# Spreading the depthwise convolution's GLUs and taps over more periods of a hand-written schedule on eight cores

## The chip, the cores and the metric

One Trainium2 chip, all eight of its cores, one launch. The metric is the time on the device of the slowest core, in microseconds. Each core does one half of the prompt of one of four batches (1024 tokens) and 16 of the 128 samples (8 tokens each); the cores exchange nothing.

## The reference

One layer of a hybrid decoder. Cut to its three groups:

```
proj = x @ w_in                       # 2048 -> 6672
# conv group (512 channels = 4 blocks of 128)
u  = glu_a * sigmoid(glu_b)
hc = causal depthwise conv, width 31, of u     # prompt: zeros before; samples: state_conv before
out_conv = silu(layer_norm(hc + conv_b)) * silu(conv_gate)
# deltanet group (8 heads x 128): conv of width 4 + silu on q, k, v, l2 norm of q and k,
# gated delta rule over the tokens, rms norm, silu gate
# memory group (4 heads x 128): attention over 256 memory tokens, silu gate
y = layer_norm(alpha * x + [out_conv, out_dn, out_mem] @ w_out)
```

The states (last 30 rows of u, last 3 rows of q, k and v, the delta state) and the memory's keys and values are outputs, too.

## The kernel before

The phase that is changed projects the input and runs the deltanet; the output projection and the memory attention follow in a second phase. The first phase is an order written out by hand. It has 20 periods, b = -2 to 17, of 24 steps, j = 0 to 23; slot(b, j) = 24(b+2)+j. All engines go through the same slots in the same order, each with its own list of what it does in a slot, and meet through semaphores alone. An engine never goes ahead in its list past a wait, so a wait holds up everything behind it on that engine.

In a period these run beside each other:

- **The input projection** of step n = b+2, in chunks (n, x, j) of 16 matmuls with 343 to 471 columns into PSUM banks 0 and 1. n = 0 to 7 are the eight heads of the first half of the prompt (keys and values only, x = 0, 1: 96 matmuls a period); n = 8 to 15 are the heads of the core's own tokens (keys, values, queries, gate: 192 matmuls); n = 16 are gates, n = 17 the memory's keys and values. So periods up to b = 5 are light in projection, b = 6 to 14 heavy. Each chunk is then convolved (width 4): ScalarE takes the first tap out of PSUM (line 927), VectorE adds three (line 1196), ScalarE applies SiLU (line 961), GpSimd squares (line 1355).
- **The head's preparation** of step n = b+1 (`a_step`, table `A_AT`): N at j = 0 (norms; VectorE ends it with line 1142, GpSimd takes it up in lines 1313 and 1314), D (decays; GpSimd lines 1320 and 1323), T (transposes; VectorE line 1080), G, Aq, Qt, L0 to L5 (a doubling series; GpSimd's first term Y0, line 1338, is needed by PE in L1), W, X.
- **The token loop** (`hop`): two heads at a time in two lanes, one of three steps of a tile in each slot: PE (lines 660, 675, 681), VectorE (lines 1098 and 1107), ScalarE (lines 938 and 943). For own tokens an output stage follows (ScalarE line 1020, GpSimd line 1389, VectorE lines 1256 and 1263).
- **The conv group**, block c = 0 to 3. Its GLU comes in three pieces (c, jj), each 16 matmuls with the gate weights and 16 with the others, 394 columns, in bank 4 (line 731; table C_MM), between them a tanh on ScalarE (line 1008, C_SG), at the end a product on VectorE (lines 1229 and 1234, C_GLU). The product goes to ubuf (own tokens, 1054 columns) and usamp (samples). Then 31 **own taps** on VectorE, each one instruction over 1024 columns in float32 (line 1248, the first one line 1245), and 31 **sample taps** on GpSimd, each two instructions over 128 columns (lines 1375 and 1377, the first line 1372), in the slots of C_TAP; GpSimd does in slot s+1 what the table has for s.

With one ubuf, block c+1's GLU can be written only after block c's taps. Block c starts in slot 62 + 52c: its GLU takes 24 slots, its own and sample taps the next 34 (block 3: own taps 85 slots, sample taps 28). In slots: GLUs 62-85, 114-137, 166-189, 218-241; own taps 87-120, 139-172, 191-224, 243-327; sample taps the same, the last 243-270.

SyncE issues in order, for each block: the outputs of the last rows (`conv_out`, after the block's GLU), for c = 2 then 24 small copies of decay rows (line 575; they wait for the step D of n = 7, in slot 193), then, after the block's sample taps (s_ctap), the load of the next block's history of samples (line 577), which the first sample tap of that block waits for (s_chist). The third GLU piece of block c waits for s_ctap of block c-1, as it writes usamp.

Weights come in blocks of 128 columns, 512 KB, into four places; `RING` is the order for each place, and GpSimd issues the next load of a place (`load_w`, line 210) when the last matmul that reads it is done. Up to n = 9 the projection uses two places and the GLUs the other two.

Of the kernel before, what the change touches and what calls it, by code (L numbers as in the profile page):

```python
# [7 lines left out]
F32 = mybir.dt.float32  # L8
BF = mybir.dt.bfloat16
# [44 lines left out]
def build_nc():  # L54
# [48 lines left out]


    RING = [[] for _ in range(4)]
    for n in range(10):
        for x in range(2 if n < 8 else 4):
            RING[2 + x if n == 1 else x % 2].append(("P", n, x))
    for c in range(4):
        for x in range(2):  # L110
            RING[2 + x].append(("C", c, x))
    for n in range(10, 17):
        for x in range(4):
            RING[x].append(("P", n, x))
    for x0 in (0, 2):
# [38 lines left out]
    with ExitStack() as es:  # L154
# [120 lines left out]
        onb = [sb(dl2, [128, 2, 128], BF) for _ in range(2)]  # L275
        sqj = [sb(dl2, [128, 128], BF) for _ in range(2)]
        kT = [sb(dl2, [128, 1024], BF) for _ in range(4)]
        qT = [sb(dl2, [128, 1024], BF) for _ in range(4)]
        trs = qT[2][0:64, 0:768].rearrange("p (r n) -> p r n", n=128)
        utap = qT[3][:, 0:256].bitcast(F32).rearrange("p (s l) -> p s l", l=8)  # L280
        vT = [sb(dl2, [128, 1024], BF) for _ in range(2)]
        accs = sb(dl2, [128, 684])
        acc = [accs[:, 342 * i:342 * i + 342] for i in range(2)]
# [74 lines left out]
        for c in range(4):  # L360
            for j in range(3):
                for i in range(6):
                    todo = []
                    for q in range(32 * i // 6, 32 * (i + 1) // 6):
                        x = 1 - q // 16
                        if not todo or todo[-1][0] != x:
                            todo.append([x, q % 16, q % 16])
                        todo[-1][2] = q % 16
                    C_MM[C0[c] + 8 * j + i + i // 3] = [(c, j, x, k0, k1) for x, k0, k1 in todo]
                C_SG[C0[c] + 8 * j + 3] = (c, j)  # L370
                C_GLU[C0[c] + 8 * j + 7] = (c, j)
            n_own, n_samp = (34, 34) if c < 3 else (85, 28)
            for i in range(n_own):
                own_t = range(31 * i // n_own, 31 * (i + 1) // n_own)
                samp_t = range(31 * i // n_samp, 31 * (i + 1) // n_samp) if i < n_samp else ()
                C_TAP[C0[c] + 25 + i] = (c, list(own_t), list(samp_t))

        def slot(b, j):
            return 24 * (b + 2) + j
# [92 lines left out]
        def pair_no(n, p):  # L472
            return 4 * ((n - 8) // 2) + p + 1
# [71 lines left out]
        with nc.Block() as block:  # L545
            @block.sync
            def _(e):
# [13 lines left out]

                def conv_out(c):
                    e.wait_ge(s_glu, 3 * c + 3)
                    e.dma_start(out=oconv_p[c], in_=ubuf[:, 1024:1054]).then_inc(s_up, 16)
                    e.dma_start(out=oconv_new[c].rearrange("p (s l) -> p s l", l=8), in_=usamp[:, :, 30:38]).then_inc(s_un, 16)

                for c in range(3):
# [292 lines left out]
            def _(e):  # L860
# [30 lines left out]
                for b in range(-2, 18):  # L891
                    for j in range(24):
# [52 lines left out]
                        for c in P_END.get(prev(b, j, 3), []):  # L945
                            n, x, jj = c
                            if x == 3 or n >= 16:
                                continue
                            h, w = n % 8, CH3[jj][1]
                            dst = (kT[n % 4], vT[n % 2], qT[n % 4])[x]  # L950
                            e.wait_ge(s_cv, CONVN[c])
                            if jj == 0 and x == 0 and n >= 4:

                                e.wait_ge(s_kq[n % 2], kq_no(n - 4, 7))
                            if jj == 0 and x == 2 and n == 10:
                                e.wait_ge(s_rows2, 16 * 24)
                            if jj == 0 and x == 2 and n == 11:
                                e.wait_ge(s_ctap, 4)
                            if jj == 0 and x == 1 and n >= 2:
                                e.wait_ge(s_aPE, A_PE[n - 2, "T"])  # L960
                            e.activation(out=dst[:, 342 * jj:342 * jj + w], in_=acc[CONVN[c] % 2][:, 0:w], func=AF.Silu).then_inc(s_sil, 1)  # L961
# [61 lines left out]
            def _(e):  # L1023
# [59 lines left out]
                for b in range(-2, 18):  # L1083
                    for j in range(24):
# [68 lines left out]
                            e.tensor_tensor(out=P0[:].rearrange("p t n -> p (t n)"), in0=ps[:, 512 * 5:512 * 7], in1=decC[:].rearrange("p t n -> p (t n)"), op=ALU.mult).then_inc(s_aD, 1)  # L1153
                        elif what == "Aq":
                            e.wait_ge(s_aPE, A_PE[n, "Aq"])
                            if n == 9:
                                o.wait()
                                e.wait_ge(s_glu, 12)
# [60 lines left out]
                        if slot(b, j) in C_GLU:  # L1219
# [6 lines left out]
                            if jj == 2 and c:  # L1226
                                e.wait_ge(s_ctap, c)
                            if jj < 2:
                                e.tensor_tensor(out=ubuf[:, c0:c0 + w], in0=psb[4][:, 0:w], in1=sgt[:, 0:w], op=ALU.mult).then_inc(s_glu, 1)  # L1229
                            else:  # L1230
                                if c:
                                    e.wait_ge(s_up, 16 * c)
                                    e.wait_ge(s_un, 16 * c)
                                o.inc(e.tensor_tensor(out=ubuf[:, 788:1054], in0=psb[4][:, 0:266], in1=sgt[:, 0:266], op=ALU.mult))
                                e.tensor_tensor(out=usamp[:, :, 30:38], in0=psb[4][:, 266:394].rearrange("p (s l) -> p s l", l=8),
                                                in1=sgt[:, 266:394].rearrange("p (s l) -> p s l", l=8), op=ALU.mult).then_inc(s_glu, 1)
                        if slot(b, j) in C_TAP:
                            c, own_t, samp_t = C_TAP[slot(b, j)]
                            hv = hc[:, c, 0:1024]
                            for q in own_t:  # L1240
                                cw = pv[:, PV_CW + 31 * c + q:PV_CW + 31 * c + q + 1]
                                src = ubuf[:, q:1024 + q]
                                if q == 0:
                                    e.wait_ge(s_glu, 3 * c + 3)
                                    o.inc(e.tensor_scalar(out=hv, in0=src, scalar1=cw, scalar2=pv[:, PV_CB + c:PV_CB + c + 1], op0=ALU.mult, op1=ALU.add))
# [28 lines left out]
            def _(e):  # L1274
# [14 lines left out]
                for b in range(-2, 18):  # L1289
                    for j in range(24):  # L1290
# [71 lines left out]
                                n_sqr += 1  # L1362

                        if slot(b, j) - 1 in C_TAP:
                            c, own_t, samp_t = C_TAP[slot(b, j) - 1]
                            hs = hc[:, c, 1024:1152].rearrange("p (s l) -> p s l", l=8)
                            for q in samp_t:
                                cw = pv[:, PV_CW + 31 * c + q:PV_CW + 31 * c + q + 1]
                                if q == 0:
                                    e.wait_ge(s_glu, 3 * c + 3)  # L1370
# [807 lines left out]
```

## Time and profile before

| | us |
|---|---|
| median of 3 runs | 1343.38 |
| lowest, highest | 1340.74, 1412.34 |
| the profiled execution | 1348.57 |
| its span on the slowest core (7) | 1347.0 |
| spans of the eight cores | 1329.0 to 1347.0 |
| PE busy on core 7 | 1074.6 (80%) |
| VectorE busy | 845.4 (63%) |
| ScalarE busy | 600.8 (45%) |
| GpSimd busy | 591.6 (44%) |

The span is from the first to the last instruction of a core. Busy times are unions of an engine's instructions; waits, register work and the issue of DMAs are not in them. Shares over the whole span are means over phases with different limits, so the rows below are taken by stretches.

### The profile page before, as it was taken

Reading aid. Unit: us, or ns where it says so; the run is one execution under the profiler, and the core shown is the slowest. Engines: PE = TensorE matmul, PEld = TensorE weight load, DVE = VectorE, ACT = ScalarE, POOL = GpSimd, SP = SyncE. Lnnn points to the kernel's source line nnn. Section 1 sums busy time; section 2 is a strip of 40 time slices with the busy share of each in tenths; the row PEclk is TensorE's granted clock in tenths of the full one; section 3 lists DMA queues with packets and bytes.
Section 4 is the critical chain, followed back from the end, with each engine's and each line's share of the span. In section 5 each row is a group of like instructions: output and inputs, shape, how many; then the busy total and the mean of one; then the engine's idle time right before and its main releaser. Section 6 shows DMA issues by size and latency. Waiting matters only on the chain. (4 is left out here: it accounts for less than half of the span.)

```text
span 1347.0 us, 33114 instructions; the slowest of 8 cores (1329.0 to 1347.0 us)
## 1 busy us (share of the span) xinstructions
PE 1074.6 (80%) x11252; PEld 640.2 (48%) x11252; DVE 845.4 (63%) x1593; ACT 600.8 (45%) x1420; POOL 591.6 (44%) x629
## 2 busy tenths in 40 slices
PE   1677996797779788978788899999866788499994
PEld 0445553454446455645455555555643445244442
DVE  0244448967975898486788867664541464457777
ACT  0343553453435344444455555655442455323333
POOL 2032147865882966278342423424311001346653
PEclk9787898798789899999899999999987899699998
DMA  9991131032114112422132221422465848967772
GB/s 139 156 139 18 18 65 17 18 49 42 18 24 67 33 33 40 67 42 37 33 55 38 41 49 33 84 52 34 80 115 93 144 88 156 195 203 231 242 227 115
DMA packets 56067, 112.18 MB, mean 83 GB/s; under 512 B 21072, under 2 KB 35792, under 8 KB 53072
## 3 DMA queue, kind: packets, MB, share of 16 engines
q0 software_dynamic: 23712, 66.79, 30.6%
q1 hardware_dynamic: 32192, 43.28, 10.9%
q8 instruction: 95, 1.56, 0.5%
q14 instruction: 68, 0.56, 0.1%
HBM read 156.38 MB, written 21.07 MB: 132 GB/s over the span
## 5 line engine op out<-in xcount | busy, mean ns | idle before, releaser
L713 PE MATMUL ps<-t 128*128 128x345 bf16 (+3 forms) x2496 | 496.8, 343 | 59.2 <-DMA t<-xp 35.3
L713 PEld LDWEIGHTS ps<-t 128*128 128x128 bf16 x2496 | 233.8, 103 | 204.2 <-issue 68.6
L1196 DVE SCALAR_TENSOR_TENSOR t<-ps,t 128x342 f32<-128x342 f32 (+1 forms) x360 | 204.8, 569 | 97.2 <-ACT t L927 81.2
L1248 DVE SCALAR_TENSOR_TENSOR t<-t 128x1024 f32<-128x1024 f32 x120 | 166.5, 1388 | 5.0
L210 POOL DMA_DIRECT2D t<-w_blk x76 | 45.1, 593 | 258.2 <-PE ps L713 154.9
L1660 PE MATMUL ps<-t 128*128 128x512 bf16 x576 | 133.4, 387 | 3.7 <-DVE t L1845 3.7
L1355 POOL TENSOR_TENSOR t<-t 128x342 bf16<-128x342 bf16 (+1 forms) x72 | 58.9, 819 | 157.1 <-ACT t L961 140.2
L1375 POOL TENSOR_SCALAR t<-t 128x128 f32<-128x128 f32 x120 | 109.3, 911 | 12.6 <-POOL t L1377 10.3
L1176 DVE TENSOR_TENSOR t<-ps,t 128x512 bf16<-128x512 f32 x85 | 58.7, 690 | 75.7 <-PE ps L829 73.9
L927 ACT ACTIVATE t<-ps,t 128x342 f32<-128x342 f32 (+1 forms) x120 | 66.1, 551 | 86.5 <-PE ps L713 86.0
L943 ACT CAST t<-t 128x128 bf16<-128x128 f32 x128 | 38.6, 301 | 142.5 <-DVE t L1107 115.9
L1377 POOL TENSOR_TENSOR t<-t 128x128 f32<-128x128 f32 x120 | 82.8, 690 | 18.1 <-POOL t L1375 0.4
L1660 PEld LDWEIGHTS ps<-t 128*128 128x128 bf16 x576 | 54.6, 99 | 70.3 <-issue 9.5
L961 ACT ACTIVATE t<-t 128x342 bf16<-128x342 f32 (+1 forms) x120 | 59.0, 491 | 59.7 <-DVE t L1196 59.3
L660 PE MATMUL ps<-t 128*128 128x128 bf16 x120 | 27.8, 232 | 69.4 <-ACT t L943 69.1
L731 PE MATMUL ps<-t 128*128 128x394 bf16 x384 | 78.7, 338 | 2.2 <-DVE t L1229 2.2
L228 PE MATMUL ps<-t 128*128 128x384 bf16 x384 | 70.5, 339 | 5.4 <-PEq L545 5.4
L1107 DVE SCALAR_TENSOR_TENSOR t<-t,ps 128x128 f32<-128x128 f32 x120 | 40.9, 340 | 43.6 <-PE ps L685 28.2
L1080 DVE TENSOR_TENSOR t<-ps,t 128x1024 bf16<-128x1024 bf16 x34 | 41.4, 1217 | 35.2 <-PE ps L782 18.4
L1389 POOL TENSOR_TENSOR t<-t 128x2 f32<-128x2 f32 x32 | 22.3, 701 | 77.0 <-DVE t L1256 77.0
L228 PEld LDWEIGHTS ps<-t 128*128 128x128 bf16 x384 | 38.6, 102 | 36.4 <-issue 14.7
L1338 POOL TENSOR_TENSOR t<-t 64x512 bf16<-64x512 bf16 x34 | 44.4, 1307 | 24.5 <-DVE t L1153 21.2
(254 smaller groups left out, 2042.6 us busy)
## 6 DMA issues: line engine op xcount, KB each, us to landing
t<-w_blk POOLq DMA_DIRECT2D x76, 512.0 KB, 5.5
t<-xres SPq DMA_DIRECT2D x18, 512.0 KB, 5.3
t<-sdelta SPq DMA_DIRECT2D x16, 512.0 KB, 6.5
odelta_s<-t SPq DMA_DIRECT2D x16, 512.0 KB, 4.0
y<-t SPq DMA_DIRECT2D x8, 1024.0 KB, 4.7
t<-w_out POOLq DMA_DIRECT2D x3, 2048.0 KB, 27.8
t<-xo POOLq DMA_DIRECT2D x2, 2364.0 KB, 68.4
t<-ck POOLq DMA_DIRECT2D x4, 1024.0 KB, 9.2
```

Of the source, the lines that this page charges most:

```text
L228: ins = e.matmul(out=psb[bank][:, 0:n], lhsT=wt(w)[:, k, :], rhs=xO[:, k, c0:c0 + n], start=k == 0, stop=k == 15)
L713: ins = e.matmul(out=psb[ci % 2][:, 0:n_], lhsT=wt(w)[:, k, :], rhs=m[:, k, c0:c0 + n_], start=k == 0, stop=k == 15)
L731: ins = e.matmul(out=psb[4][:, 0:w], lhsT=wt(("C", c, x))[:, k, :], rhs=xO[:, k, c0:c0 + w], start=k == 0, stop=k == 15)
L927: e.activation(out=acc[CONVN[c] % 2][:, 0:w], in_=bk[:, 3:3 + w], func=AF.Copy, scale=pv[:, PV_QW + 4 * fc + 3:PV_QW + 4 * fc + 4]).then_i ...
L961: e.activation(out=dst[:, 342 * jj:342 * jj + w], in_=acc[CONVN[c] % 2][:, 0:w], func=AF.Silu).then_inc(s_sil, 1)
L1176: e.tensor_tensor(out=Yn[:].rearrange("p t n -> p (t n)"), in0=psb[7], in1=Yb[(k - 1) % 2][:].rearrange("p t n -> p (t n)"), op=ALU.add).t ...
L1196: ins = e.scalar_tensor_tensor(out=av[:, 0:w], in0=bk[:, q:q + w], scalar=pv[:, PV_QW + 4 * fc + q:PV_QW + 4 * fc + q + 1], in1=av[:, 0:w] ...
L1248: o.inc(e.scalar_tensor_tensor(out=hv, in0=src, scalar=cw, in1=hv, op0=ALU.mult, op1=ALU.add))
L1355: e.tensor_tensor(out=dst[:, a0:a0 + w], in0=q[:, a0:a0 + w], in1=q[:, a0:a0 + w], op=ALU.mult).then_inc(s_sqr, 1)
L1375: o.inc(e.tensor_scalar(out=utap[:], in0=usamp[:, :, q:q + 8], scalar1=cw, scalar2=None, op0=ALU.mult))
L1377: ins = e.tensor_tensor(out=hs, in0=hs, in1=utap[:], op=ALU.add)
L1660: ins = e.matmul(out=psb[OB[u]][:], lhsT=mixT[:, k, 128 * ti:128 * ti + 128], rhs=wo[k // 4][:, k % 4, 512 * nb:512 * nb + 512], start=k = ...
```

## The change

- The GLUs stand in tables of their own: block c starts in slot s0 and each of its pieces takes w slots, (62, 8), (88, 13), (128, 12), (166, 10). They are over in slots 85, 125, 163 and 195.
- The own taps run in slots 86-138, 139-190, 191-249, 250-394, the sample taps in 86-119, 127-160, 165-192, 196-229.
- As a GLU is now written while the taps of the block before still read theirs, u has three places: ubuf for blocks 0 and 3, the region of the fourth block's result (hc[:, 3]) for block 1, and the last part of the query buffers (qall) for block 2. trs and utap, which lay in the query buffers, move to aq[0] and osb[1]. Some waits move with them.
- The projection's n = 9 uses all four places for weights.

```
-    for n in range(10):
+    for n in range(9):
         for x in range(2 if n < 8 else 4):
             RING[2 + x if n == 1 else x % 2].append(("P", n, x))
...
-    for n in range(10, 17):
+    for n in range(9, 17):
...
-        qT = [sb(dl2, [128, 1024], BF) for _ in range(4)]
-        trs = qT[2][0:64, 0:768].rearrange("p (r n) -> p r n", n=128)
-        utap = qT[3][:, 0:256].bitcast(F32).rearrange("p (s l) -> p s l", l=8)
+        qall = sb(dl2, [128, 4160], BF)
+        qT = [qall[:, 1024 * i:1024 * i + 1024] for i in range(4)]
+        trs = aq[0][0:64, 0:6, :]
+        utap = osb[1][:, 0, :].rearrange("p (s l) -> p s l", l=8)
+        U = [ubuf, hc[:, 3, 0:1054], qall[:, 2048:2048 + 2108].bitcast(F32), ubuf]
...
-        C0 = [62 + 52 * c for c in range(4)]
+        GLU = [(62, 8), (88, 13), (128, 12), (166, 10)]
+        OWN_TAPS = [(86, 139), (139, 191), (191, 250), (250, 395)]
+        SAMP_TAPS = [(86, 120), (127, 161), (165, 193), (196, 230)]
...
+            s0, w = GLU[c]
+            n_mm = w // 2 - 1
             for j in range(3):
+                for i in range(2 * n_mm):
+                    x, i0 = 1 - i // n_mm, i % n_mm
+                    C_MM[s0 + w * j + i + i // n_mm] = [(c, j, x, 16 * i0 // n_mm, 16 * (i0 + 1) // n_mm - 1)]
+                C_SG[s0 + w * j + n_mm] = (c, j)
+                C_GLU[s0 + w * j + 2 * n_mm + 1] = (c, j)
+        for s in range(OWN_TAPS[0][0], OWN_TAPS[3][1]):
+            at = []
+            for turns in (OWN_TAPS, SAMP_TAPS):
+                at.append([(c, q) for c, (s0, s1) in enumerate(turns) if s0 <= s < s1
+                           for q in range(31 * (s - s0) // (s1 - s0), 31 * (s - s0 + 1) // (s1 - s0))])
+            C_TAP[s] = at
...
+                            if L and ot_no(n, t) == 1:
+                                e.wait_ge(s_ctap, 4)
...
-                            if jj == 0 and x == 2 and n == 10:
-                                e.wait_ge(s_rows2, 16 * 24)
-                            if jj == 0 and x == 2 and n == 11:
-                                e.wait_ge(s_ctap, 4)
...
+                            if n == 8:
+                                e.wait_ge(s_rows2, 16 * 24)
```

The GLU product, the taps and `conv_out` read and write U[c] where they had ubuf.

## Rows read from the trace of the kernel before

**Rows 1.** VectorE, line 1142, the whole span: length, first and last start

```profile
L1142 DVE TENSOR_SCALAR t<-t x17: 171/172/357, 73.0 to 957.6; 128x8 f32<-128x8 f32 x17
```

**Rows 2.** Busy time by windows; windows are periods b = -1, 1 to 12, 14

```profile
core 7: us, PE busy (x) PEld busy (x) DVE busy (x) ACT busy (x) POOL busy (x), PEclk, DMA share, GB/s
73.00:114.60 41.60, 32.42 (x421) 20.44 (x421) 17.49 (x31) 17.10 (x29) 11.55 (x11) 0.84 0.61 97
...
170.00:220.30 50.30, 40.08 (x488) 24.75 (x485) 32.73 (x59) 22.44 (x48) 25.07 (x28) 0.92 0.31 51
220.30:277.60 57.30, 43.60 (x476) 26.34 (x475) 50.38 (x69) 22.47 (x47) 50.51 (x53) 0.80 0.06 11
277.60:324.20 46.60, 39.46 (x488) 24.38 (x488) 28.60 (x55) 23.29 (x49) 20.01 (x25) 0.97 0.41 65
324.20:379.50 55.30, 41.95 (x442) 24.80 (x442) 50.51 (x69) 22.56 (x47) 49.00 (x48) 0.75 0.06 11
379.50:432.50 53.00, 45.79 (x533) 28.48 (x532) 30.70 (x55) 24.11 (x50) 25.16 (x30) 0.93 0.30 46
432.50:498.40 65.90, 51.50 (x537) 30.79 (x537) 60.19 (x92) 28.12 (x70) 51.65 (x58) 0.90 0.22 36
498.40:566.00 67.60, 62.86 (x635) 38.00 (x634) 44.71 (x81) 29.70 (x74) 33.32 (x38) 0.97 0.29 48
566.00:622.70 56.70, 47.71 (x559) 29.32 (x557) 43.64 (x88) 29.21 (x81) 40.95 (x57) 1.00 0.33 53
622.70:688.20 65.50, 53.81 (x572) 32.88 (x571) 46.30 (x96) 31.57 (x94) 30.86 (x41) 0.90 0.23 39
688.20:746.40 58.20, 49.50 (x569) 30.95 (x569) 48.23 (x100) 31.84 (x93) 21.64 (x20) 0.97 0.23 40
746.40:803.20 56.80, 49.91 (x573) 30.98 (x570) 44.83 (x96) 31.73 (x93) 18.83 (x20) 0.97 0.25 44
803.20:855.00 51.80, 47.98 (x572) 30.01 (x570) 36.31 (x91) 31.35 (x93) 18.32 (x21) 1.00 0.27 45
...
907.30:957.60 50.30, 47.77 (x572) 30.39 (x571) 22.07 (x51) 25.75 (x69) 17.06 (x16) 0.97 0.25 43
```

**Rows 3.** Waits in period b = 4: us in total, times, longest

```profile
ACT t L943 <- DVE t L1107: 12.6, 7, 3.4
...
PE ps L660 <- ACT t L943: 9.5, 5, 4.1
```

**Rows 4.** Own taps after the first: ns least/median/most, first and last start

```profile
L1248 DVE SCALAR_TENSOR_TENSOR t<-t x120: 1270/1282/3086, 204.8 to 783.9; 128x1024 f32<-128x1024 f32 x120
```

**Rows 5.** Timeline of VectorE in b = 5 and in b = 9

```profile
388.73 1.23 DVE L1080 TENSOR_TENSOR t<-ps,t 128x1024 bf16<-128x1024 bf16 x1 [4.18 <-POOL t L1314]
...
630.18 0.46 DVE L1263 TENSOR_TENSOR t<-t 128x256 bf16<-128x256 f32 x1 [5.25 <-POOL t L1389]
```

**Rows 6.** Timeline of SyncE's issues, and issues of DMAs by line

```profile
400.02 0.56 SPq L577 DMA_DIRECT2D t<-sconv  x1
...
433.14 16.82 SPq L575 DMA_DIRECT2D t<-t  x24
...
529.02 0.62 SPq L577 DMA_DIRECT2D t<-sconv  x1
...
t<-sconv SPq DMA_DIRECT2D x1, 240.0 KB, 6.3
...
t<-w_blk POOLq DMA_DIRECT2D x76, 512.0 KB, 5.5
```

**Rows 7.** GpSimd, sample taps after the first, as rows 4

```profile
L1375 POOL TENSOR_SCALAR t<-t x120: 595/620/1697, 198.8 to 645.3; 128x128 f32<-128x128 f32 x120
L1377 POOL TENSOR_TENSOR t<-t x120: 452/455/1549, 199.5 to 646.1; 128x128 f32<-128x128 f32 x120
```

More of the change, by code:

```diff
@@ L354, in aq_half @@
             return aqS[third(n)] if half_ else aqF[n % 2]
-        C0 = [62 + 52 * c for c in range(4)]
+        GLU = [(62, 8), (88, 13), (128, 12), (166, 10)]
+        OWN_TAPS = [(86, 139), (139, 191), (191, 250), (250, 395)]
+        SAMP_TAPS = [(86, 120), (127, 161), (165, 193), (196, 230)]
         C_MM, C_SG, C_GLU, C_TAP = {}, {}, {}, {}
         for c in range(4):
+            s0, w = GLU[c]
+            n_mm = w // 2 - 1
             for j in range(3):
[L362 to L376, printed above, removed]
+                for i in range(2 * n_mm):
[9 more added lines that the diff above has]
+            C_TAP[s] = at
         def slot(b, j):
@@ L563, in conv_out @@
                     e.wait_ge(s_glu, 3 * c + 3)
-                    e.dma_start(out=oconv_p[c], in_=ubuf[:, 1024:1054]).then_inc(s_up, 16)
+                    e.dma_start(out=oconv_p[c], in_=U[c][:, 1024:1054]).then_inc(s_up, 16)
                     e.dma_start(out=oconv_new[c].rearrange("p (s l) -> p s l", l=8), in_=usamp[:, :, 30:38]).then_inc(s_un, 16)
@@ L1228, in _ @@
                             if jj < 2:
-                                e.tensor_tensor(out=ubuf[:, c0:c0 + w], in0=psb[4][:, 0:w], in1=sgt[:, 0:w], op=ALU.mult).then_inc(s_glu, 1)
+                                e.tensor_tensor(out=U[c][:, c0:c0 + w], in0=psb[4][:, 0:w], in1=sgt[:, 0:w], op=ALU.mult).then_inc(s_glu, 1)
                             else:
@@ L1233, in _ @@
                                     e.wait_ge(s_un, 16 * c)
-                                o.inc(e.tensor_tensor(out=ubuf[:, 788:1054], in0=psb[4][:, 0:266], in1=sgt[:, 0:266], op=ALU.mult))
+                                o.inc(e.tensor_tensor(out=U[c][:, 788:1054], in0=psb[4][:, 0:266], in1=sgt[:, 0:266], op=ALU.mult))
                                 e.tensor_tensor(out=usamp[:, :, 30:38], in0=psb[4][:, 266:394].rearrange("p (s l) -> p s l", l=8),
@@ L1237, in _ @@
                         if slot(b, j) in C_TAP:
-                            c, own_t, samp_t = C_TAP[slot(b, j)]
-                            hv = hc[:, c, 0:1024]
-                            for q in own_t:
+                            for c, q in C_TAP[slot(b, j)][0]:
+                                hv = hc[:, c, 0:1024]
                                 cw = pv[:, PV_CW + 31 * c + q:PV_CW + 31 * c + q + 1]
-                                src = ubuf[:, q:1024 + q]
+                                src = U[c][:, q:1024 + q]
                                 if q == 0:
@@ L1364, in _ @@
                         if slot(b, j) - 1 in C_TAP:
-                            c, own_t, samp_t = C_TAP[slot(b, j) - 1]
-                            hs = hc[:, c, 1024:1152].rearrange("p (s l) -> p s l", l=8)
-                            for q in samp_t:
+                            for c, q in C_TAP[slot(b, j) - 1][1]:
+                                hs = hc[:, c, 1024:1152].rearrange("p (s l) -> p s l", l=8)
                                 cw = pv[:, PV_CW + 31 * c + q:PV_CW + 31 * c + q + 1]
```

## The prediction

> **What bounds the kernel now.** I read the trace by periods, because the program is an order written out by hand: slot s is step j of period b, s = 24(b+2)+j, and every engine walks the slots in that order. A mark for the start of each period is the small VectorE instruction of line 1142, issued once per step "N", in slot 24(b+2)+1 [rows 1]. Cutting the span at these marks gives the busy time of each engine per period [rows 2]; the reader is to compare three columns there, the length, PE and DVE. (Other cores have the same lengths within about 3 us.)
>
> Light periods (b up to 5) hold one half of the input projection, heavy ones (b = 6 to 14) all of it. A heavy period without any depthwise work (b = 12) takes 51.8 us with PE busy 48.0: PE bounds it. b = 7 holds 22 of the 24 slots of the fourth GLU and takes 67.6 with PE at 62.9: PE bounds it, too. Light periods are not PE's: b = 3 takes 46.6 with PE 39.5 and DVE 28.6, and b = -1, which lacks the token loop, 41.6 with DVE 17.5; they are a chain of short steps from engine to engine. Where 22 taps stand in one period (b = 2, 4, 6), DVE is busy 50.4 of 57.3, 50.5 of 55.3 and 60.2 of 65.9 us, and the waits say how this reaches PE: in b = 4 ScalarE waits 12.6 us for the state update of line 1107, which is queued on DVE behind taps, and PE 9.5 us for ScalarE's copy [rows 3]. So the token loop through the DVE queue bounds periods that are full of taps, PE those of the heavy projection, GpSimd neither, save at two places that come below.
>
> **Counting what moves.** All from the slot tables of the code; an own tap is one DVE instruction, 1.28 us by its median, 120 plus 4 first ones [rows 4].
> Own taps per period, before, b = 1 to 11: 8, 22, 5, 22, 5, 22, 8, 8, 9, 9, 6. After, b = 1 to 14: 6, 14, 14, 14, 14, 13, 13, 8, 5, 5, 5, 5, 5, 2.
> GLU work (one unit = one channel block = 96 matmuls) in b = 1 to 5, before: 0.58, 0.25, 0.75, 0.08, 0.92, in sum 2.58; after: 0.79, 0.62, 0.62, 0.62, 0.80, in sum 3.45. In heavy periods 1.0 before, 0.13 after (slots 192 to 195).
> Sample taps (GpSimd, two instructions each) in b = 1 to 9, before: 8, 22, 5, 22, 5, 22, 8, 23, 8; after in b = 1 to 7: 9, 22, 16, 19, 27, 19, 13, and none later.
>
> **Part 1, the fourth GLU leaves PE-bound periods.** b = 7 has PE busy 62.9 against 48.0 in b = 12 [rows 2], 14.9 us for 0.92 unit, so 16.2 a unit. 0.87 unit goes: -14.1 us. The other end: 67.6 - 51.8 = 15.8 us less 8 taps at 0.65 us (below) is 10.6, times 0.87/0.92: -10. I take -14, since b = 7 is 93% PE, as b = 12 is.
>
> **Part 2, the same GLU work enters light periods.** Ends: 0 (PE has idle time there) and +14.1 (nothing hides it). Between them, two equations from the rows: b = 2 and 4 have a mean of 56.3 us at 22 taps and 0.17 unit; b = 3 and 5 have 49.8, or 47.7 when b = 5's stall of 4.2 us (part 4) is counted by itself, at 5 taps and 0.83 unit; with b = -1's 41.6 as base this gives 0.64 us per tap and 3.5 us per unit. 0.87 x 3.5 = +3 us.
>
> **Part 3, the own taps.** Their number doesn't change, and neither does their split: 62 in b = 1 to 5 before and after, 62 in heavy periods. Price of one in a light period 0.64 us. In heavy ones: b = 6, (65.9 - 51.8)/22 = 0.64; b = 10, (58.2 - 51.8)/9 = 0.71; b = 11, (56.8 - 51.8)/6 = 0.83. As long as the price is constant the spreading is worth nothing: b = 2, 4 and 6 get shorter by about 5 us each, b = 3 and 5 longer by as much, b = 7 takes 5 more taps (+3), b = 12 and 13 take 5 that they did not have (+3 to +4 each). With prices of 0.64 to 0.83 the sum is within 3 us of nothing. What could make it a gain is that the price rises with density; in light periods the bound of that is: 14 taps cost no more than 5 do, so four periods at 47.7 instead of 52: -17 us. The price measured at 5 to 22 taps shows no such knee, and at 6 to 9 taps in heavy periods it is no lower; I take -2.
>
> **Part 4, waits on GpSimd that go.** GpSimd runs behind DVE wherever sample taps are dense. Before: in b = 9 DVE stands 5.25 us before line 1263 for GpSimd's power of line 1389, which is queued behind sample taps of block 3 [rows 5]. b = 9 is 13.7 us longer than b = 12, of which 9 taps explain 6.4; so this lag explains up to 7. After the change the last sample tap is in slot 229 (b = 7), before the first output stage. In b = 5 DVE stands 4.2 us before line 1080 for GpSimd's line 1314, behind the sample taps of block 1 that end in slot 173 [rows 5]. After, block 1's end in slot 161, but blocks 0, 1 and 3 still cross the start of a period (b = 2, 4, 7). Gain between -5 and -11; I take -10.
>
> **Part 5, waits on GpSimd and SP that come.** The third GLU piece of block c writes the one buffer usamp and so waits until block c-1's sample taps are over. Before, 16 slots lay between; now the pairs are taps to 120, GLU 125; 161 and 163; 193 and 195. Two slots are 4.4 us in a light period (53.0/24 each) and 5.5 in b = 6. How far GpSimd lags: block 1's taps ended (SP's next load starts then) at 400.0, when DVE, by its marks at 379.5 and 432.5, had been in slot 173 at 388.3: 11.7 us; block 2's at 529.0 against 520.9: 8.1 [rows 1, 2, 6]. If that stayed, the waits would be 11.7 - 4.4 = 7.3 at slot 163 and up to 11.7 - 5.5 = 6.2 at slot 195. It should be less: a pair of GpSimd instructions of a sample tap takes 0.62 + 0.455 = 1.07 us by its medians, but up to 1.7 and 1.55 each [rows 7], and in b = 2, at 22 own taps, (50.5 - 11.6)/22 = 1.77. At 14 own taps an interpolation gives 1.5. So GpSimd's load would be 11.6 + 16 x 1.5 = 36 us in b = 3, 40 in b = 4, but 11.6 + 27 x 1.5 = 52 in b = 5, all of the period: it falls behind there, just ahead of slot 195. I take 3 us at slot 163 and 3.5 at slot 195. DVE then stands still with the token loop's steps and the taps behind it, and PE's next GLU piece (slot 166) and the ScalarE copies wait for these.
> SP: it works through its list in order. When slot 193 lets it go it issues 24 small row copies, 16.8 us in all, and only then the history load of block 3, which lands 6.3 us later [rows 6]. Before, GpSimd needed that history at slot 244. Now it needs it at slot 197. From slot 193 at about 433 that is 433 + 17 + 6 = 456, where slot 197 is at 443.5: GpSimd stands still for some 13 us, and behind it are the weight load that line 210 issues in slot 198 (needed in slot 204, at 462.7) and the step Y0 of slot 200 (needed by PE in slot 204). GpSimd reaches both by about 459 and 464, so they are some 2 us late. Bounds 0 and 13; I take 2. The new wait's total: 3 + 3.5 + 2 = +8.5, between 0 and 26.5.
> The interpolation could be wrong: the maxima in [rows 7] are 1.1 us over the medians, as if a GpSimd instruction stood still for a whole tap. If each own tap still catches one, the pair stays at up to 1.77 us, GpSimd's load in b = 5 is 11.6 + 27 x 1.77 = 59 us, longer than the period, and the new waits come near their upper end; rival 2 takes that up. The Trainium skill, SBUF — State Buffer, "Who interferes with whom", states such an exclusion: a VectorE instruction with two SBUF inputs and a GpSimd one that reads SBUF lock each other out for the whole instruction, not for a share of it. The maxima agree with it.
>
> **Part 6, at nothing.** The buffers move (trs to aq[0], utap to osb[1], U in three places); sizes and engines are the same. ScalarE's waits for s_rows2 and s_ctap in n = 10 and 11 go; both had been met by then (the sample taps of block 3 end about 20 us ahead of the second). DVE's wait for s_rows2 in b = 7 comes 24 slots (over 60 us) after the row copies are let go, which take 17; the cover is those slots. The ring gives n = 9 four places instead of two from b = 7 on; a load lands in 5.5 us [rows 6] against the six slots, some 13 us, for which a block is used, so nothing was waited for. The ScalarE wait for s_ctap in b = 9 is for slot 230's event.
>
> **Sum.** -14 + 3 - 2 - 10 + 8.5 = -14.5, say -14 us. The profiled execution took 1348.6 us (its span 1347.0); it lies 5.2 above the median of the runs shown, 1343.4. After: 1334.5 for such an execution, 1329 in the median. Slices after the last period (390 us of output projection and attention) do not change.
>
> **Rivals.**
> 1. The price of a tap does rise with density, so that the light periods fall to the length of those with few taps. For it: DVE is 88 to 91% busy at 22 taps and would be about 76% at 14, and the granted clock is only 0.80 and 0.75 in b = 2 and 4 against 0.97 in b = 3 [rows 2], which the GLU matmuls would lift. Against it: the flat prices of part 3. -14 - 15 = -29 us: 1314.
> 2. The lag stays as measured and reaches the token loop in full: part 5 is 26.5 instead of 8.5. +4 us: 1347. If GLU work in light periods isn't hidden either (part 2 at 14 instead of 3), +15: 1358. This is the case that ends slower: its place is slots 163, 193 to 204 of DVE and GpSimd, its price the sum of these waits, and the point from which the kernel is slower than before is new waits of over 23 us. For it: b = 5 and 9 show that a GpSimd lag does reach DVE. Against it: the lags were measured where own taps were densest, and at the end of block 0 it was smaller.
> 3. The new waits cancel the old ones exactly and spreading is worth nothing: -14 + 3 = -11, within the forecast's own range.
> That the taps should not run as the slots say is no case: each block's GLU ends at least 14 slots before its first own tap (block 0 one slot, as before).
>
> **How the numbers follow.** Forecast, -25 to 0 us: 0.55. Rival 1, -26 to -38: 0.23. Rival 2: 0.16 up to +12 us, 0.06 beyond (0.05 of it over +27). The range leaves out the last and a little of the first two: 1305 to 1352. A difference of under 2%, 27 us, is about what a measurement of this kernel can tell from no change. Faster by over 2% is most of rival 1, 0.22; slower by over 2% 0.05; the rest, 0.73, within 2%.
>
> **What the changed profile would show.** Period lengths by the same marks: b = 7 at 56 to 58 (part 1), b = 9 at about 55 (parts 3 and 4), b = 12 and 13 at 54 to 56, b = 3 at 51 and b = 5 at 53 to 58, b = 6 at 60 to 63. DVE idle before the GLU instructions of slots 163 and 195, released by GpSimd (part 5); GpSimd idle before block 3's first sample tap, released by SP's load. I would be wrong if light periods came out at 47 to 48 (rival 1), or if b = 5 and 6 together took over 130 us (rival 2).

## The result

The changed kernel took 1329.0 us in the median (1327.8 to 1329.8) against 1343.4 before, 14.4 us less; the ratio is 0.9899, 95% interval 0.9877 to 0.9921. Here and below, medians and ratios leave out the executions in which four cores of the chip had a lower granted clock and took longer. The forecast was 1329, a loss of 14 us. The profiled execution took 1329.0 us with spans of 1309.5 to 1327.5. VectorE and GpSimd do the same work:

```profile
PE 1058.8 (80%) x11234; PEld 632.6 (48%) x11252; DVE 844.0 (64%) x1593; ACT 598.0 (45%) x1420; POOL 580.8 (44%) x629
```

Busy time by period, cut at the same marks (line 1142 again), as [rows 2]: b = -1, then 1 to 9 and 12 to 14. This core is another one than before; most single periods differ by 0 to 3 us from core to core, b = 0 and 5 by about 4.

```profile
core 0: us, PE busy (x) PEld busy (x) DVE busy (x) ACT busy (x) POOL busy (x), PEclk, DMA share, GB/s
70.30:111.50 41.20, 32.43 (x421) 20.47 (x421) 17.52 (x31) 17.07 (x29) 11.57 (x11) 0.83 0.66 105
165.30:211.50 46.20, 42.70 (x527) 26.60 (x524) 29.14 (x56) 23.22 (x50) 24.97 (x30) 1.00 0.33 55
211.50:259.20 47.70, 38.81 (x495) 24.06 (x495) 39.26 (x63) 22.86 (x49) 42.02 (x47) 1.00 0.07 13
259.20:310.10 50.90, 41.17 (x492) 25.17 (x489) 39.29 (x64) 23.21 (x49) 40.90 (x51) 0.90 0.33 50
310.10:361.20 51.10, 39.01 (x479) 23.92 (x478) 40.67 (x64) 22.38 (x47) 39.51 (x49) 0.97 0.30 48
361.20:416.80 55.60, 46.31 (x516) 28.40 (x515) 40.82 (x64) 24.50 (x51) 48.80 (x57) 0.91 0.12 21
416.80:484.50 67.70, 51.76 (x546) 30.90 (x544) 49.28 (x83) 27.58 (x70) 48.65 (x64) 0.90 0.33 54
484.50:544.40 59.90, 49.63 (x549) 30.35 (x547) 49.37 (x83) 27.22 (x69) 35.65 (x44) 0.94 0.25 43
544.40:602.70 58.30, 50.24 (x559) 31.10 (x557) 42.60 (x86) 29.07 (x81) 17.48 (x17) 0.94 0.23 41
602.70:662.50 59.80, 51.07 (x569) 31.60 (x568) 42.19 (x93) 31.40 (x93) 17.20 (x19) 0.94 0.22 40
...
773.30:827.20 53.90, 48.47 (x572) 30.09 (x570) 43.79 (x96) 31.43 (x93) 19.52 (x21) 1.00 0.24 43
827.20:885.90 58.70, 51.58 (x571) 31.52 (x570) 43.82 (x96) 31.56 (x93) 17.98 (x20) 0.94 0.32 59
885.90:935.50 49.60, 46.62 (x572) 29.75 (x570) 25.35 (x54) 25.68 (x69) 17.89 (x16) 1.00 0.25 44
```

Read against [rows 2]: b = 2 fell from 57.3 to 47.7 us with DVE busy 39.3 instead of 50.4; b = 7 from 67.6 to 59.9 with PE busy 49.6 instead of 62.9. But b = 6 did not get shorter at all, b = 5 is longer, and b = 13, which had no taps, has grown from 52.4 (a period's worth of PE work) to 58.7. A sum that came out at the forecast hides periods that did not.

Of these 6.3 us in b = 13 only about half is the price of its five taps. The granted clock of TensorE, a mean over the period, was 1.00 in it on all eight cores before. After, it was 1.00 on three cores, where b = 13 took 55.7 us, 0.97 on four (57.2) and 0.94 on one, the core above (58.7). PE's busy time differs by the same amounts. Core 7 before, core 2 after, and a stretch of core 0 after:

```profile
855.00:907.30 52.30, 48.05 (x571) 30.02 (x570) 36.27 (x90) 31.35 (x93) 17.78 (x20) 1.00 0.36 66
...
823.40:879.20 55.80, 48.71 (x572) 30.03 (x570) 43.89 (x96) 31.55 (x93) 17.97 (x20) 1.00 0.36 63
...
844.40:847.70 3.30, 3.30 (x18) 2.03 (x17) 1.64 (x4) 0.49 (x2) 2.47 (x3) 0.50 0.00 0
```

The lower mean comes from short stretches like this one at the lower of the two levels, 1.2 GHz in place of 2.4: core 0 has two in b = 13, core 1 has one, core 2 has none, and each goes with 1.5 us. So heavy periods are to be compared at one clock. From the mark to core 0's first such stretch PE was busy for 13.8 of 17.2 us, and for 13.9 of 17.2 in the same part of core 2's period; why the clock fell on the one and not on the other, no run shows.

To compare kernels below I take each period's length on all eight cores, from the same marks, and its median. What lies between the first and the last mark of a core is the sum, without the second phase, which takes 388 us on the median core before and after but varies by core between 382 and 392. These are worked out from the marks of each profile (us):

```
b                -1    0    1    2    3    4    5    6    7    8    9   10   11   12   13   14 | sum
before         42.2 53.2 48.7 57.4 46.5 55.3 53.0 65.9 67.6 56.7 63.8 57.4 56.9 51.8 52.4 50.3 | 879.0
after          40.4 53.6 46.2 47.7 50.8 51.2 55.5 67.4 59.0 58.5 58.5 57.1 54.3 53.9 57.2 50.4 | 861.3
sp_order       41.7 51.9 47.2 47.7 50.8 51.7 55.0 67.7 59.8 58.2 59.9 56.4 54.3 53.9 58.7 49.7 | 864.0
ring_old       41.4 52.4 47.1 47.7 51.0 51.7 56.8 64.8 59.8 58.2 60.0 56.4 54.3 53.9 58.7 49.7 | 863.2
own_old        42.1 51.9 48.6 57.8 45.3 60.2 48.2 69.1 57.1 54.5 58.2 56.7 56.9 51.8 52.4 49.5 | 862.7
nosamp_before  42.3 52.6 50.7 56.2 46.8 53.8 48.6 64.7 67.4 54.6 58.5 58.1 56.8 51.8 52.4 50.3 | 865.1
nosamp_own_old 41.5 51.8 49.0 57.5 44.6 55.9 45.8 66.2 57.7 54.5 58.1 56.7 56.9 51.8 52.4 49.6 | 853.0
nosamp_after   41.9 52.8 46.3 47.8 46.6 49.4 50.7 62.3 57.8 57.7 59.8 56.4 54.3 53.9 58.4 49.6 | 846.2
late_glu       41.4 51.8 46.4 47.7 50.7 50.0 53.5 66.5 59.1 58.2 59.1 56.4 54.3 53.9 58.6 49.6 | 857.0
glu3_few_before 42.6 51.9 49.5 57.2 46.4 57.3 48.8 65.1 58.7 57.7 64.1 58.1 56.8 51.7 52.4 49.2 | 870.1
glu3_few_after 41.6 51.9 46.2 47.7 51.0 51.1 54.6 68.1 58.9 58.5 58.6 57.1 54.2 54.5 57.3 51.5 | 863.7
c3_dense       40.5 52.7 47.4 47.7 51.5 51.4 56.2 65.8 59.4 58.3 60.0 58.8 56.4 51.8 52.4 50.2 | 860.6
act_samp       41.2 52.6 47.2 50.9 47.4 51.6 51.9 58.1 58.7 59.0 59.8 56.4 54.3 53.7 58.3 49.6 | 849.0
act_c3         41.4 52.5 47.2 50.0 47.4 51.7 52.3 58.3 59.1 58.8 59.4 58.8 56.9 51.8 52.4 50.3 | 849.0
```

Each row is one execution. Periods that no edit reaches, b = -1 and 0, differ by up to 2 us; two edits that changed nothing in the time, sp_order and ring_old, lie 2.7 and 1.9 above the changed kernel's sum; and the eight cores of one execution lie 5 to 13 us apart. So a difference of sums under 3 us is taken as none. Names of runs are explained below. The sum fell by 17.7 us, 1.8 of it in b = -1, which no edit reaches; the time fell by 14.4.

The waits that the prediction saw coming are there. VectorE's timeline, before the third products of blocks 2 and 3, and before the transposes' product in b = 3; GpSimd before block 3's first sample tap:

```profile
268.58 1.22 DVE L1080 TENSOR_TENSOR t<-ps,t 128x1024 bf16<-128x1024 bf16 x1 [6.07 <-POOL t L1315]
...
351.98 0.43 DVE L1236 TENSOR_TENSOR t<-ps,t 128x266 f32<-128x266 f32 x1 [4.95 <-POOL t L1377]
...
428.57 0.43 DVE L1236 TENSOR_TENSOR t<-ps,t 128x266 f32<-128x266 f32 x1 [7.57 <-POOL t L1377]
...
442.44 0.43 POOL L1372 TENSOR_SCALAR t<-t 128x128 f32<-128x128 f32 x1 [7.00 <-DMA t<-sconv]
```

and SyncE's issues before it, with the history load behind the 24 row copies, as worked out from [rows 6]:

```profile
419.15 16.67 SPq L577 DMA_DIRECT2D t<-t  x24
435.93 0.62 SPq L579 DMA_DIRECT2D t<-sconv  x1
```

Both waits of [rows 5] are gone from where they stood: VectorE's longest wait at line 1264 (before: 1263) for GpSimd's line 1389 is 2.6 us now. The one before line 1080 came back two periods earlier, at the end of block 0's sample taps, and is longer.

### The profile page after: what moved, and what is told of

Its sections match the earlier page's. It is cut to its first block and busy times, and to the rows that moved or that the text cites. A ratio compares the mean times of both kernels' runs of the same rounds, so it can differ in the third digit from the quotient of the medians.

```text
span 1327.5 us, 33096 instructions; the slowest of 8 cores (1309.5 to 1327.5 us)
## 1 busy us (share of the span) xinstructions
PE 1058.8 (80%) x11234; PEld 632.6 (48%) x11252; DVE 844.0 (64%) x1593; ACT 598.0 (45%) x1420; POOL 580.8 (44%) x629
## 5 line engine op out<-in xcount | busy, mean ns | idle before, releaser
L715 PE MATMUL ps<-t 128*128 128x345 bf16 (+3 forms) x2496 | 489.7, 340 | 55.9 <-DMA t<-xp 32.8
L1249 DVE SCALAR_TENSOR_TENSOR t<-t 128x1024 f32<-128x1024 f32 x120 | 162.4, 1353 | 4.9
L1660 PE MATMUL ps<-t 128*128 128x512 bf16 x558 | 130.3, 386 | 5.9 <-DVE t L1845 4.3
L1356 POOL TENSOR_TENSOR t<-t 128x342 bf16<-128x342 bf16 (+1 forms) x72 | 65.4, 908 | 156.5 <-ACT t L961 155.0
L1375 POOL TENSOR_SCALAR t<-t 128x128 f32<-128x128 f32 x120 | 99.3, 828 | 14.2 <-POOL t L1377 11.7
L1178 DVE TENSOR_TENSOR t<-ps,t 128x512 bf16<-128x512 f32 x85 | 58.6, 690 | 71.8 <-PE ps L831 70.5
L1660 PEld LDWEIGHTS ps<-t 128*128 128x128 bf16 x576 | 54.5, 99 | 70.0 <-issue 8.9
L733 PE MATMUL ps<-t 128*128 128x394 bf16 x384 | 83.4, 338 | 4.0 <-ACT t L1008 2.2
L1377 POOL TENSOR_TENSOR t<-t 128x128 f32<-128x128 f32 x120 | 75.5, 629 | 17.8
L662 PE MATMUL ps<-t 128*128 128x128 bf16 x120 | 27.5, 229 | 58.2 <-ACT t L947 57.2
L228 PEld LDWEIGHTS ps<-t 128*128 128x128 bf16 x384 | 39.3, 103 | 37.5 <-issue 16.5
```

The source lines that it names most:

```text
L228: ins = e.matmul(out=psb[bank][:, 0:n], lhsT=wt(w)[:, k, :], rhs=xO[:, k, c0:c0 + n], start=k == 0, stop=k == 15)
L715: ins = e.matmul(out=psb[ci % 2][:, 0:n_], lhsT=wt(w)[:, k, :], rhs=m[:, k, c0:c0 + n_], start=k == 0, stop=k == 15)
L733: ins = e.matmul(out=psb[4][:, 0:w], lhsT=wt(("C", c, x))[:, k, :], rhs=xO[:, k, c0:c0 + w], start=k == 0, stop=k == 15)
L1178: e.tensor_tensor(out=Yn[:].rearrange("p t n -> p (t n)"), in0=psb[7], in1=Yb[(k - 1) % 2][:].rearrange("p t n -> p (t n)"), op=ALU.add).t ...
L1249: o.inc(e.scalar_tensor_tensor(out=hv, in0=src, scalar=cw, in1=hv, op0=ALU.mult, op1=ALU.add))
L1356: e.tensor_tensor(out=dst[:, a0:a0 + w], in0=q[:, a0:a0 + w], in1=q[:, a0:a0 + w], op=ALU.mult).then_inc(s_sqr, 1)
```

## The experiments

**Own taps back in their old slots (own_old).**

```
-        OWN_TAPS = [(86, 139), (139, 191), (191, 250), (250, 395)]
+        OWN_TAPS = [(87, 121), (139, 173), (191, 225), (243, 328)]
```

> The changed kernel with the own taps alone back in their old slots (87-120, 139-172, 191-224, 243-327); GLUs, sample taps, buffers and the ring as changed. Theory A, the price of an own tap rises with density: periods b = 2 and 4 come back from 47.7 and 51 us to 55 to 57, b = 3 and 5 fall by 3 to 5, and the whole is 8 to 14 us slower than the changed kernel (1337 to 1343). Rival B, the flat price of the prediction: what b = 2 and 4 lose, b = 3, 5, 12 and 13 give back, and the time is within 3 us of the changed kernel (1327 to 1332).

Measured: 1328.4 us, ratio 0.9887 (0.9871 to 0.9902), sum 862.7. Spreading the own taps was worth 1.4 us by the sum and nothing by the time, which is no difference, as rival B had it. But not because nothing happened: b = 1 to 5 are 260.1 in this run and 251.4 after, b = 6 to 14 are 506.2 and 516.3. Spreading wins 9 us in light periods and loses 10 in heavy ones. The windows of this run, b = 2, 3 and 4 on core 4, where b = 2 is 1.7 us longer and b = 3 is 3.0 longer than on the median core:

```profile
214.40:273.90 59.50, 47.97 (x494) 28.09 (x492) 51.37 (x70) 23.52 (x49) 51.90 (x56) 0.82 0.11 18
273.90:322.20 48.30, 43.62 (x501) 26.22 (x500) 28.14 (x54) 23.45 (x49) 28.46 (x41) 0.89 0.33 53
322.20:381.40 59.20, 45.49 (x485) 26.89 (x485) 51.94 (x71) 22.50 (x47) 46.03 (x50) 0.86 0.23 37
```

Where 22 taps stand, DVE is again 86 and 88% busy and the period 58 to 60 us on the median core. A low clock does not explain that: on three cores b = 2 was granted 0.91 here, against 0.80 in [rows 2], and still took 56.7 us against 57.3.

The sample taps stand in the same slots in both kernels, and yet VectorE waits for them less here. The two waits before the GLU products are 3.7 us together on this core and 3.7 to 8.1 on all eight, against 12.5, and 9.6 to 14.3 on all eight of the changed kernel and of ring_old; the wait of 6.1 us before line 1080 is on no core of this run. Waits of VectorE, after and own_old:

```profile
DVE t L1236 <- POOL t L1377: 12.5, 2, 7.6
...
DVE t L1236 <- POOL t L1377: 3.7, 2, 2.0
```

So most of the new waits came with the spreading of the own taps, not with the sample taps' new slots.

**84 of the 96 GLU matmuls of block 3 left out, in the old place and in the new (glu3_few_before, glu3_few_after).** In the matmul loop of C_MM, on each kernel:

```
+                                if c == 3 and 0 < k < 15:
+                                    continue
```

> The kernel before, with only 2 of the 16 matmuls in each of the six accumulations of block 3's GLU (84 of its 96 matmuls are left out, so block 3 of the conv group isn't computed rightly); all its slots, waits and products stay. It measures what these matmuls cost in heavy periods. The prediction's part 1: 84/96 of 16.2 us is 14 us less, all in b = 7 (67.6 to 54). Rival: 10 us, as the difference of periods gave at its other end.

> The changed kernel with the same 84 matmuls of block 3's GLU left out; there they stand in b = 4, 5 and 6. The prediction's part 2 has 3.5 us a unit in light periods: 3 us less, in b = 5. Rival: fully hidden, 0 to 1; other rival: nothing hides them, 10 us or more.

Measured before: 1335.3 us, ratio 0.9950 (0.9932 to 0.9969), sum 870.1, which is 8.9 less, and b = 7 is 58.7 instead of 67.6, 8.9 less. (b = 4 and 5 moved by 2 and 4 us in opposite directions; b = 5 was between 49.6 and 53.2 on the cores before.) The window of b = 7 on core 7, the core of [rows 2]:

```profile
487.80:546.70 58.90, 49.56 (x551) 30.33 (x550) 43.54 (x81) 29.18 (x74) 32.52 (x38) 0.97 0.30 50
```

PE's busy time fell by 13.3 us from [rows 2], the period by only 8.7, at the same granted clock. PE is still busy for 84% of the period; what holds the rest was not taken apart. After: 1329.1 us, ratio 0.9894 (0.9872 to 0.9916), sum 863.7; nothing gained, so in light periods these matmuls are hidden.

**29 of each block's 31 sample taps left out: before, after, and with old own taps (nosamp_before, nosamp_after, nosamp_own_old).**

```
+                                if 0 < q < 30:
+                                    continue
```

> The kernel before with 29 of the 31 sample taps of each block left out on GpSimd (the samples' convolution isn't computed rightly). It measures all that GpSimd's lag costs there. Theory: the lag costs what VectorE waits for it, 4 us in b = 5 and 5 to 7 in b = 9, so the marks come to 868 to 871 instead of 879. Rival: the GpSimd taps also slow VectorE's own ones all over b = 1 to 9, and 15 us or more go.

> The changed kernel with the same sample taps left out. Theory: the waits of VectorE for GpSimd at slots 163 and 195 and before the transposes (4.9 + 7.6 + 6.1 us) and PE's of 3.2 us go, and the marks fall by 15 to 20 us (861 to about 844), more than in the kernel before, as block after block of sample taps now follows without a pause. Rival: VectorE's queue itself sets the length of b = 4 to 6, and 5 us or less go.

> The changed kernel with the own taps in their old slots and with 29 of 31 sample taps of each block left out. Against the changed kernel with sample taps left out (846.2 us from the first mark to the last) it gives the worth of spreading the own taps with no lag of GpSimd in the way; against the kernel before with them left out (865.1) the worth of moving the GLUs alone. Theory: the GLUs' move is worth 9 us, as leaving out 84 of block 3's matmuls in the old place showed, and spreading the rest: 856. Rival: all of it is the GLUs' move, whose products, tanh and weight loads count as well: 847.

Measured: 1330.2 us, ratio 0.9910 (0.9892 to 0.9928), sum 865.1; 1313.1, ratio 0.9783 (0.9767 to 0.9798), sum 846.2; 1319.7, ratio 0.9828 (0.9797 to 0.9858), sum 853.0. What the sample taps cost is the difference to the same kernel with them:

| kernel | by the sum, us | by the time, us |
|---|---|---|
| before | 13.9 | 12.9 |
| own_old: GLUs and sample taps moved | 9.7 | 8.7 |
| after: own taps spread, too | 15.1 | 15.9 |

Before, most of it stands in b = 5 and 9, as read from [rows 5]; after, in b = 3 to 6. Moving the GLUs and sample taps made GpSimd's lag about 4 us cheaper, and spreading the own taps made it 5 to 7 us dearer, as the waits of own_old have it. Without sample taps b = 2 to 7 of the changed kernel are:

```profile
core 7: us, PE busy (x) PEld busy (x) DVE busy (x) ACT busy (x) POOL busy (x), PEclk, DMA share, GB/s
213.20:261.00 47.80, 38.83 (x494) 24.06 (x494) 39.57 (x63) 22.93 (x49) 14.91 (x14) 1.00 0.18 31
261.00:307.80 46.80, 40.50 (x491) 24.60 (x488) 39.03 (x63) 23.27 (x49) 14.09 (x13) 0.93 0.30 45
307.80:357.40 49.60, 39.97 (x475) 24.45 (x475) 40.36 (x64) 22.45 (x47) 14.70 (x16) 0.94 0.33 52
357.40:408.40 51.00, 44.18 (x519) 27.01 (x517) 40.05 (x63) 24.56 (x51) 13.39 (x12) 0.96 0.14 22
408.40:471.60 63.20, 51.72 (x547) 31.29 (x545) 49.59 (x83) 27.67 (x70) 17.91 (x20) 0.92 0.32 51
471.60:529.50 57.90, 48.61 (x549) 29.65 (x547) 47.91 (x83) 27.39 (x69) 19.57 (x18) 0.97 0.26 44
```

DVE is as busy as in the rows of after; only what it waits for is gone. Without sample taps moving the GLUs is worth 12.1 us by the sum (865.1 to 853.0) and 10.5 by the time, nearer to the 9 us that were expected than to all of it; spreading the own taps is worth 6.8 and 6.6.

**The history load ahead of the row copies (sp_order).** On SyncE, for c = 2:

```
                     conv_out(c)
-                    if c == 2: (wait for the step D of n = 7, the 24 copies)
                     e.wait_ge(s_ctap, c + 1)
                     e.dma_start(out=usamp[:, :, 0:30], in_=sconv[c + 1]).then_inc(s_chist, 16)
+                (after the loop over c: the wait and the 24 copies)
```

> The changed kernel with one thing in another order on SyncE: the history load of block 3 is issued ahead of the 24 row copies of 16.7 us. GpSimd's wait of 7 us before block 3's first sample tap should be gone or under 3 us. Prediction's part 5: it costs 2 us at the end, so b = 6 gets shorter by 2 and the time is 1327. Rival: it is covered wholly by what GpSimd has in reserve, 0 us; other rival: it goes through to the token loop in full, -7 us.

Measured: 1328.7 us, ratio 0.9888 (0.9874 to 0.9902), sum 864.0, b = 6 67.7 against 67.4 in the changed kernel. The load now goes first,

```profile
430.79 0.56 SPq L572 DMA_DIRECT2D t<-sconv  x1
431.51 20.35 SPq L577 DMA_DIRECT2D t<-t  x24
```

and GpSimd's 7 us before block 3's first sample tap are gone (the longest wait for a history load left is block 2's). The time is the same: GpSimd had those 7 us to spare.

**Room between the last sample tap and the GLU product (late_glu).**

```
+        LATE = [0, 0, 2, 4]
-                C_GLU[s0 + w * j + 2 * n_mm + 1] = (c, j)
+                C_GLU[s0 + w * j + 2 * n_mm + 1 + (LATE[c] if j == 2 else 0)] = (c, j)
-        SAMP_TAPS = [(86, 120), (127, 161), (165, 193), (196, 230)]
+        SAMP_TAPS = [(86, 120), (127, 161), (166, 194), (200, 234)]
```

> The changed kernel with more room between a block's last sample tap and the GLU product that waits for it: the third product of block 2 in slot 165 instead of 163, of block 3 in 199 instead of 195, the sample taps of blocks 2 and 3 in 166-193 and 200-233. Theory: VectorE's waits of 4.9 and 7.6 us for GpSimd are on the path; they shrink to under 2 us each, b = 4 and 6 get shorter, and the time falls by 6 to 10 us (1319 to 1323). Rival: what stood behind them on VectorE would have waited for something else anyway, 0 to -3 us.

Measured: 1326.9 us (1324.6 to 1341.0), ratio 0.9891 (0.9858 to 0.9925), sum 857.0: 4 us less between the marks and 2 in the median time, which the interval does not tell from nothing. The waits before the product shrank from 12.5 us in two to 0.6 in one, but now VectorE waits for GpSimd a few instructions later, in b = 6 (timeline of VectorE):

```profile
429.40 1.23 DVE L1081 TENSOR_TENSOR t<-ps,t 128x1024 bf16<-128x1024 bf16 x1 [6.82 <-POOL t L1316]
```

Two slots or six: GpSimd is late, and whatever needs it next waits.

**The old ring (ring_old).** In RING, `range(9)` and `range(9, 17)` are `range(10)` and `range(10, 17)` again.

> The changed kernel with the old order of weight places (step n = 9 on two places instead of four). The prediction's part 6 put this at nothing: 1329 within 2 us. Rival: the loads of n = 9 come late on two places and b = 7 gets longer by 2 to 5 us.

Measured: 1330.0 us, ratio 0.9898 (0.9884 to 0.9912), sum 863.2, b = 7 59.8: nothing, as part 6 had it.

**Block 3's own taps closer (c3_dense).** In OWN_TAPS, `(250, 395)` becomes `(250, 328)`.

> The changed kernel with block 3's 31 own taps in slots 250 to 327 instead of 250 to 394. By the marks of the run with all own taps in their old slots, b = 12 to 14 give back 2 + 5 + 1 us and b = 9 to 11 take 2 to 3 more: 4 to 6 us less in the sum of the periods (861 to about 856). Rival: a flat price, 0 within 1.5 us.

Measured: 1326.4 us, ratio 0.9870 (0.9847 to 0.9893), sum 860.6. b = 12 and 13 went back to 51.8 and 52.4, b = 10 and 11 rose by 1.7 and 2.1; the sum says flat, as the rival had it. The time is 3 us lower than of the changed kernel, in intervals that overlap.

**GpSimd relieved (act_samp).** On top of late_glu and sp_order ScalarE makes each sample tap's product, one slot ahead of GpSimd and into four buffers; GpSimd only adds, one slot later than it did:

```
+                                if m >= 4:
+                                    e.wait_ge(s_ctap, m - 3)
+                                e.activation(out=utaps[m % 4][:], in_=usamp[:, :, q:q + 8], func=AF.Copy, scale=...)
...
-                                o.inc(e.tensor_scalar(out=utap[:], in0=usamp[:, :, q:q + 8], ...))
```

> The changed kernel with the later GLU products and the earlier history load, and with the product of each sample tap made by ScalarE (one activation over 128 columns, four buffers, one slot ahead) so that GpSimd only adds. GpSimd's work in a sample tap falls from 1.07 us or more to about 0.5. Theory, GpSimd's lag costs 15 us of the changed kernel: VectorE's waits for it before lines 1080 and 1236 go, b = 3 to 6 get 10 us shorter, and the time is 1317 to 1321. Rival: ScalarE, whose copies are steps of the token loop, gets late in its turn, and half or more of it is lost: 1324 to 1330.

Measured: 1320.6 us, ratio 0.9835 (0.9810 to 0.9861), sum 849.0, by the sum 8 us under late_glu and by the time 6. No wait of VectorE for GpSimd but the output stage's (13 of up to 2.6 us) is left. b = 6 fell to 58.1, b = 3 to 47.4; b = 2 rose from 47.7 to 50.9. Groups of instructions of this run:

```profile
L1391 POOL TENSOR_TENSOR t<-t 128x128 f32<-128x128 f32 x120 | 78.3, 653 | 88.9 <-ACT t L1021 81.2 <-POOL t L1391 5.1 <-PE ps L714 1.4
L1021 ACT ACTIVATE t<-t 128x128 f32<-128x128 f32 x120 | 48.0, 408 | 1.7 <-POOL t L1391 1.7
```

GpSimd is idle 81 us before its adds, until ScalarE's product is there: it has time in hand and nobody waits for it.

**Both (act_c3).**

> The version with ScalarE's products and block 3's own taps in slots 250 to 327. The two were measured at 849.0 and 860.6 us between the marks, against 861.3 for the changed kernel. If they add up: 848 and a time of 1318 to 1320. Rival: the taps that come earlier meet PE-bound periods at their price, and it is the same as without (849, 1320.5).

Measured: 1315.7 us, ratio 0.9797 (0.9779 to 0.9815), sum 849.0. Between the marks the rival holds. The time is 5 us less than of act_samp; the kernel before, measured beside each, was 2 us less, too, so that 3 are left, and the marks do not say where. It is the fastest complete version here, 26 us under the kernel before.

## Why the prediction was right, and where it was not

In sum, from the first mark to the last, the change is worth 17.7 us: 12.1 for the GLUs' move and 6.8 for the spread taps, both with sample taps out of the way, less 1.2 as GpSimd's lag costs 15.1 instead of 13.9. The forecast had -11, -2 and -1.5. The 1.2 is itself two terms: 4.2 less by the move, 5.4 more by the spreading, which so gives back most of what it wins. Three of the forecast's lists of taps add up to 123 or 125 and not to 124; that shifts no term by more than a tap's price.

**Parts 1 and 2, the GLUs' move:** right in the sum (-12 for -11), mis-sized in both terms. 84 of the 96 matmuls cost 8.9 us in b = 7, so 0.87 unit costs 8.9, not 14; the end that came from the difference of periods, 10, was the better one, because PE's busy time in a period is not its length. In light periods they cost nothing where I had 3. Of the 12.1, b = 7 has 9.7 (67.4 to 57.7); the rest is under the 3 us that sums can tell.

**Part 3, the own taps:** this is the step that failed. "The price measured at 5 to 22 taps shows no such knee" is wrong. Without GpSimd's lag, b = 2 goes from 57.5 us at 22 taps (nosamp_own_old) to 47.8 at 14, 1.2 us a tap and so nearly a whole tap's time; b = 3 from 44.6 at 5 to 46.6 at 14, 0.2 us. For b = 4 and 5 the two prices are 0.8 and 0.5 us, so the knee is there, but less sharp. What hid it was the fit: it took two kinds of periods and one slope. So rival 1 was right on light periods: b = 1 to 5 lose 12.0 us between nosamp_own_old and nosamp_after, against its bound of -17. In the changed kernel itself only b = 2 came down to 47.7, as the lag took the rest.

In heavy periods no such order shows. At a granted clock of 1.00 five taps cost 2.1 us in b = 12 and 3.3 in b = 13 (+3 to +4 each were forecast), the four between 5 and 9 in b = 10 cost 0.3 to 1.0, and one or two more in b = 11 cost 2.0 (c3_dense), so from 0.1 to over 1 us a tap around the forecast's 0.64 to 0.83. Part of what heavy periods lost goes with the clock: b = 13 at 0.94 to 0.97 took 57.2 to 58.7 us; b = 8, with 7 or 8 taps in either kernel, took 54.5 us at 1.00 on every core of own_old and 58.1 to 58.6 at 0.94 to 0.97 after, of which the clock explains 1.5 to 3 at 1.5 us per 0.03; the rest was not taken apart. Together b = 6 to 14 grow by 6.3 us without sample taps and by 10.1 with them. Closing up block 3's taps does not win this back (c3_dense, 861.3 to 860.6): b = 12 and 13 give back 6.9 us, b = 9 to 11 take 5.3.

**Part 4, waits that go:** b = 5 and 9 lose 4.4 and 5.3 us when the sample taps are left out before, as the timeline had said. Right by itself.

**Part 5, waits that come:** the places were right, the waits 4.9 and 7.6 us where 3 and 3.5 stood (the upper ends were 7.3 and 6.2, so the second lies above its own). The 24 copies delay the history load as worked out (by 16.8 us), GpSimd stands 7.0 us where I had 13, and it costs 0 where I had 2. Not seen was the wait of 6.1 us in b = 3, from sample taps of block 0 that end one slot earlier than before: there DVE used to be late itself, and with fewer own taps it comes to line 1080 sooner than GpSimd to line 1315; with the old own taps (own_old) the wait is gone. Lag is a difference between two engines; making one faster makes the other late. The price of GpSimd's lag, 10 - 8.5 in the forecast as a gain, is +1.2.

GpSimd's pair of instructions, all 120, took 109.3 + 82.8 = 192 us before, 99.3 + 75.5 = 175 after and 101.3 + 75.8 = 177 in own_old, against 129 at the medians of [rows 7]. In the mean that is 1.60 and 1.46 us a pair; after is at the 1.5 that part 5 took from its interpolation, not at 1.77. own_old with its dense own taps is 1% worse on this core and 2 to 3% in the median of the cores, so density did little to the pair; GpSimd's lag grew because VectorE came sooner.

**b = 6**, forecast at 60 to 63, took 67: 5.1 us of lag (62.3 without it), and own_old's 69.1 (66.2). b = 9, forecast at about 55, took 58.5. That the total still met the forecast is these errors cancelling, which is luck. By the forecast's terms the heavy periods should have lost 14 us (-14 of part 1, -6 of part 4, +5.5 of part 5) and the light ones nothing (+3 - 2 - 4 + 3); they lost 6.5 and 9.5. Forecast and measurement are close, the account of it is not.

## What to carry to other kernels

Read a price per instruction from periods that differ in that instruction alone and have the same granted clock; a slope through two mixtures can read flat where there is a knee. Where two engines walk one schedule, leaving one engine's optional work out, in both versions, gives its cost in a single number, and doing it for each half of the change takes a change of 1% apart when the time alone cannot: it showed that the spreading wins 7 us and hands 5 of them to the lag. A wait on a late engine moves when its place is moved (slots 163 and 195, then line 1081), and grows when the engine that waits gets faster; it goes when work is taken off the late one.

## What the runs showed of the hardware that was not expected

ScalarE took 0.41 us for a product of 128 columns in float32 with a scale per partition (line 1021), GpSimd 0.62 in the median and up to 1.72 for the same. Of GpSimd's products 42 took over 0.8 us in the kernel before, and 41 of them overlapped one of VectorE's own taps. Of ScalarE's, 33 overlapped one: they took 0.385 to 0.448 us, the other 87 took 0.386 to 0.432. The Trainium skill, SBUF — State Buffer, "Who interferes with whom", puts the lock between VectorE and GpSimd and keeps ScalarE out of it; the 0.448 agrees with that. GpSimd's add alone still took 0.65 in the mean against 0.455 in the median.
